# Rows of expert items gathered through DRAM scratch tensors in place of one-hot matmuls

### What does this kernel compute?

```python
def moe_ffn(hn, router, w_gate, w_up, w_down):
    t = hn.reshape(B * S, D)                      # 256 x 1024
    logits = (t @ router).astype(jnp.float32)
    vals, idx = lax.top_k(logits, TOP_K)          # TOP_K = 2
    w = jax.nn.softmax(vals, axis=-1)
    gate = jnp.sum(jax.nn.one_hot(idx, N_EXPERTS) * w[..., None], axis=1)
    y = jnp.zeros_like(t)
    for e in range(N_EXPERTS):                    # 8 experts, hidden width 3584
        y = y + gate[:, e:e + 1] * swiglu(t, w_gate[e], w_up[e], w_down[e])
    return y.reshape(B, S, D)
```

### What does the change do?

Two DRAM tensors of 11 x 128 rows are added, `routed` and `produced`. In the dense part of layer 0, 15 stores of a zeroed tile blank `routed` and the last four items of `produced`. After routing, GpSimd works out two row numbers for each token and writes `hn` to `routed` with four indirect DMAs. Each item after the first loads its 128 rows with one DMA (`load_x`) and TensorE transposes them. The result of each item but the last is copied to `y_out` by ScalarE and stored to `produced` (`store_y`); in the last item GpSimd reads it back with four indirect DMAs into `y_back`, and VectorE adds it to `h` with the softmax weights in four steps. The first item still takes its rows, and the last still puts its result back, with one-hot matmuls.

```diff
@@ -174,6 +174,11 @@
             steps["pool"] += 1
             ins.then_inc(pool_step, 1)
             nc.gpsimd.wait_ge(pool_step, steps["pool"])
+        routed = nc.dram_tensor("routed", (MAX_ITEMS, P, D), F32, kind="Internal").ap()
+        produced = nc.dram_tensor("produced", (MAX_ITEMS, P, D), F32, kind="Internal").ap()
+        zero_ready, zeroed = sem("zero_ready"), sem("zeroed")
+        N_ZEROED = 2 * MAX_ITEMS - (E - 1)
...
+            zero = sb("zero", [P, D], where=ph)
+            @block.gpsimd
+            def _(pool):
+                pool.wait_ge(h_added, 4)
+                nc.gpsimd.memset(zero[:], 0.0).then_inc(zero_ready, 1)
             @block.sync
             def _(sp):
+                blank = [routed[j] for j in range(MAX_ITEMS)]
+                blank += [produced[j] for j in range(E - 1, MAX_ITEMS)]
                 for c in range(C_FFN + RAW + AHEAD + 1, C_HG + RAW + AHEAD + 1):
                     load_chunk(c)
+                    if c >= C_FFN + 2 * RAW and blank:
+                        sp.wait_ge(zero_ready, 1)
+                        nc.sync.dma_start(blank.pop(), zero[:]).then_inc(zeroed, 16)
+                assert not blank
             @block.scalar
...
+            x_tok = sb("x_tok", [P, D], where=ph)
+            y_out = sb("y_out", [P, D], where=ph)
+            y_back = sb("y_back", [P, 2, TT, D], where=ph)
+            item_off = sb("item_off", [P, E], where=ph)
+            first_row = sb("first_row", [P, E], where=ph)
+            row_of = sb("row_of", [P, TT, E], where=ph)
+            row_sel = sb("row_sel", [P, TT, 2, E], where=ph)
+            row = sb("row", [P, TT, 2], U32, where=ph)
+            x_tok_loaded = sem("x_tok_loaded")
+            rows_written = sem("rows_written")
+            y_copied = sem("y_copied")
+            y_stored = sem("y_stored")
+            all_stored = sem("all_stored")
...
@@ -1627,12 +1657,28 @@
                                                                      k=2 if item[k][0] == "down" else 4),
                                       item_dram(k, e)).then_inc(raw_loaded[c % RAW], 16)
+                def load_x(i):
+                    sp.wait_ge(rows_written, 16 * 2 * TT)
+                    sp.wait_ge(gathered, 2 * i)
+                    nc.sync.dma_start(x_tok[:], routed[bass.ds(i, 1)].rearrange("e p n -> (e p) n")
+                                      ).then_inc(x_tok_loaded, 16)
+                def store_y(i):
+                    sp.wait_ge(y_copied, 2 * i + 2 + PRIMED)
+                    nc.sync.dma_start(produced[bass.ds(i, 1)].rearrange("e p n -> (e p) n"), y_out[:]
+                                      ).then_inc(y_stored, 16)
                 first = RAW + AHEAD + 1
                 with sp.Fori(0, E - 1) as i:
                     for k in range(first, PER_ITEM):
                         load(k, i, i)
+                        if k == 20:
+                            load_x(i + 1)
                     for k in range(first):
                         load(k, i + 1, i + 1)
+                    store_y(i)
                 for k in range(first, PER_ITEM):
...
@@ -1640,8 +1686,11 @@
                 with sp.If(n > E):
                     with sp.Fori(E, n) as i:
                         e = expert_on(sp, i)
+                        load_x(i)
                         for k in range(PER_ITEM):
                             load(k, i, e)
+                            if k == 12:
+                                store_y(i - 1)
                 for t in range(TT):
...
-                               allow_small_or_imprecise_dtypes=True).then_inc(moe_const, 1)
+                pool_link(nc.gpsimd.iota(iota_e[:], pattern=[[1, E]], base=0, channel_multiplier=0,
+                                         allow_small_or_imprecise_dtypes=True))
+                nc.gpsimd.tensor_scalar(first_row[:], iota_e[:], float(P), -1.0, ALU.mult, ALU.add
+                                        ).then_inc(moe_const, 1)
+                pool.wait_ge(plan_ready, 1)
+                pool_link(nc.gpsimd.tensor_tensor(item_off[:], rank[:], iota_e[:], ALU.subtract))
+                pool_link(nc.gpsimd.tensor_scalar(item_off[:], item_off[:], float(P), float((E - 2) * P),
+                                                  ALU.mult, ALU.add))
+                pool_link(nc.gpsimd.tensor_scalar(row_of[:], slot[:], float(P), None, ALU.is_gt))
+                by_t = [P, TT, E]
+                pool_link(nc.gpsimd.tensor_tensor(row_of[:], row_of[:],
+                                                  item_off[:, :].unsqueeze(1).broadcast_to(by_t), ALU.mult))
+                pool_link(nc.gpsimd.tensor_tensor(row_of[:], row_of[:], slot[:], ALU.add))
+                pool_link(nc.gpsimd.tensor_tensor(row_of[:], row_of[:],
+                                                  first_row[:, :].unsqueeze(1).broadcast_to(by_t), ALU.add))
+                for r in range(2):
+                    pool_link(nc.gpsimd.tensor_tensor(row_sel[:, :, r, :], sel[:, :, r, :], row_of[:], ALU.mult))
+                for s in (4, 2, 1):
+                    pool_link(nc.gpsimd.tensor_tensor(row_sel[:, :, :, 0:s], row_sel[:, :, :, 0:s],
+                                                      row_sel[:, :, :, s:2 * s], ALU.add))
+                pool_link(nc.gpsimd.tensor_copy(row[:], row_sel[:, :, :, 0:1].rearrange("p t r e -> p t (r e)")))
+                pool.wait_ge(zeroed, 16 * N_ZEROED)
+                for t in range(TT):
+                    for r in range(2):
+                        nc.gpsimd.indirect_dma_start(
+                            routed.rearrange("e p n -> (e p) n"),
+                            bass.IndirectOffsetOnAxis(row[:, t, r:r + 1], 0), hn[:, t, :], None
+                        ).then_inc(rows_written, 16)
+                last_item = last_item_on(pool)
+                pool.wait_ge(y_stored, 16 * last_item + 16)
+                pool.sem_inc(all_stored, 1)
+                pool.wait_ge(all_stored, 1)
+                for r in range(2):
+                    for t in range(TT):
+                        nc.gpsimd.indirect_dma_start(
+                            y_back[:, r, t, :], None, produced.rearrange("e p n -> (e p) n"),
+                            bass.IndirectOffsetOnAxis(row[:, t, r:r + 1], 0)).then_inc(y_back_loaded, 16)
...
+                act.sem_inc(y_copied, PRIMED)
+                act.sem_inc(y_stored, 16)
...
-                            act.wait_ge(onehotT_done, i + 1)
-                            act.wait_ge(scattered, 4 * i + PRIMED)
+                        elif k == 9 and last:
+                            act.wait_ge(onehotT_done, 1)
                             nc.scalar.activation(onehotT[:], bank[T_][:, 0:SEQ], ACT.Copy
                                                  ).then_inc(onehotT_ready, 1)
                         elif k == PER_ITEM - 2:
@@ -1724,8 +1811,15 @@
                                     act.wait_ge(y_done, i + 1)
                                 else:
                                     act.wait_ge(chunk_used, base + (C_MOE + PER_ITEM))
-                                nc.scalar.activation(y_hi[:, g * HALF:(g + 1) * HALF], bank[Y[g]][:, :], ACT.Copy
-                                                     ).then_inc(y_hi_ready, 1)
+                                part = slice(g * HALF, (g + 1) * HALF)
+                                if last:
+                                    nc.scalar.activation(y_hi[:, part], bank[Y[g]][:, :], ACT.Copy
+                                                         ).then_inc(y_hi_ready, 1)
+                                else:
+                                    if g == 0:
+                                        act.wait_ge(y_stored, 16 * i + 16)
+                                    nc.scalar.activation(y_out[:, part], bank[Y[g]][:, :], ACT.Copy
+                                                         ).then_inc(y_copied, 1)
                 with act.Fori(0, last_item) as i:
                     item_act(i, False)
...
@@ -1842,26 +1936,33 @@
                             hid_of(0)
                         elif k % 6 == 1 and k > 1 and k < PER_ITEM - 1:
                             hT_of(k // 6 - 1)
-                        elif k == 26 and not last:
-                            dve.wait_ge(onehotT_done, i + 1)
-                            dve.wait_ge(gathered, 2 * i + 2)
-                            onehot_of(i + 1, expert_on(dve, i + 1))
+                        elif k == 4 and last:
+                            dve.wait_ge(gathered, 2)
+                            onehot_of(i, expert_on(dve, i), 2)
+                        elif k in BACK and last:
+                            j = BACK.index(k)
+                            r, t = divmod(j, TT)
+                            dve.wait_ge(y_back_loaded, 16 * 2 * TT)
+                            if r:
+                                dve.wait_ge(combined, t + 1)
```

(104 more changed lines are left out.)

### What does the profiler show before the change?

The page is one execution under the profiler, slowest core; times in us unless marked ns, Lnnn a source line. Parts: engine busy times, 40 slices in busy tenths (PEclk is TensorE's granted clock), DMA queues, the critical chain, the costliest instruction groups (busy, mean ns, idle before and its releaser), DMA issues.

```text
span 1565.5 us, 19899 instructions
## 1 busy us (share of the span) xinstructions
PE 1520.1 (97%) x7210; PEld 1235.6 (79%) x7210; DVE 1181.7 (75%) x995; ACT 1006.5 (64%) x922; POOL 10.9 (1%) x52
## 2 busy tenths in 40 slices
PE   6889999999999899999999999999999999999997
PEld 6757888887987788878878878877887887887885
DVE  5576555545666688888888888888888888888887
ACT  5665444335564577777677767767767777776775
POOL 0000000000000000000000000000000000000000
PEclk9999999999999899999999999999999999999999
DMA  8314655555552399999989989989999998998993
GB/s 328 108 54 160 203 182 182 176 190 168 195 191 90 109 357 364 332 328 365 364 296 365 372 289 373 358 295 366 364 336 319 376 352 302 364 358 307 369 364 133
DMA packets 185198, 434.54 MB, mean 278 GB/s; under 512 B 10176, under 2 KB 10560, under 8 KB 184896
## 3 DMA queue, kind: packets, MB, share of 16 engines
q1 hardware_dynamic: 182208, 431.22, 77.1%
q10 hardware_dynamic: 2944, 2.70, 0.5%
HBM read 432.84 MB, written 1.05 MB: 277 GB/s over the span
## 4 chain that ended last, share of the span: by engine, by line
PE 90%; DVE 5%; ACT 2%; issue 1%; DMA 0%; DVEq 0%; ACTq 0%
PE bank L245 28%; PE bank L247 27%; PE bank L246 27%; DVE w_lo L210 2%; PE bank L1913 2%; PE bank L1946 2%; ACT w_hi L203 1%; PE bank L2009 1%; DVE h L1866 0%; DVE hnT_lo L331 0%; PE bank L1096 0%; PE bank L1510 0%; DVE hn L305 0%; DVE cqv L778 0%; PE bank L934 0%
## 5 line engine op out<-in xcount | busy, mean ns | idle before, releaser
L210 DVE TENSOR_TENSOR w_lo<-w_raw,w_hi 128x2048 fp32r<-128x2048 f32 (+1 forms) x407 | 928.1, 2288 | 259.3 <-ACT w_hi L203 258.4
L203 ACT ACTIVATE w_hi<-w_raw 128x2048 fp32r<-128x2048 f32 (+1 forms) x407 | 777.8, 1913 | 305.9 <-PE bank L247 303.8
L245 PE MATMUL bank<-w_hi,xT_hi 128*128 128x512 f32 x896 | 360.0, 402 | 3.0 <-DVE w_lo L210 2.2
L247 PE MATMUL bank<-w_hi,xT_lo 128*128 128x512 f32 x896 | 353.8, 395 | 0.0
L246 PE MATMUL bank<-w_lo,xT_hi 128*128 128x512 f32 x896 | 353.6, 395 | 0.0
L245 PEld LDWEIGHTS bank<-w_hi,xT_hi 128*128 128x128 f32 x896 | 168.1, 188 | 48.8 <-DVE w_lo L210 8.8
L247 PEld LDWEIGHTS bank<-w_hi,xT_lo 128*128 128x128 f32 x896 | 168.0, 187 | 40.9
L246 PEld LDWEIGHTS bank<-w_lo,xT_hi 128*128 128x128 f32 x896 | 168.2, 188 | 37.7
L245 PE MATMUL bank<-w_hi,hT_hi 128*128 128x512 f32 x448 | 178.9, 399 | 0.0
L246 PE MATMUL bank<-w_lo,hT_hi 128*128 128x512 f32 x448 | 177.0, 395 | 0.0
L247 PE MATMUL bank<-w_hi,hT_lo 128*128 128x512 f32 x448 | 176.8, 395 | 0.0
(11 more groups left out here) (280 smaller groups left out, 1308.4 us busy)
## 6 DMA issues: line engine op xcount, KB each, us to landing
w_raw<-in_moe_w_gate SPq DMA_DIRECT2D x112, 1024.0 KB, 6.4
w_raw<-in_moe_w_up SPq DMA_DIRECT2D x112, 1024.0 KB, 6.6
w_raw<-in_moe_w_down SPq DMA_DIRECT2D x112, 1024.0 KB, 6.3
w_raw<-in_hgrn_w_in SPq DMA_DIRECT2D x16, 1024.0 KB, 5.5
w_raw<-in_ffn_w_gate SPq DMA_DIRECT2D x14, 1024.0 KB, 5.1
w_raw<-in_ffn_w_up SPq DMA_DIRECT2D x14, 1024.0 KB, 5.1
w_raw<-in_ffn_w_down SPq DMA_DIRECT2D x14, 1024.0 KB, 4.9
w_raw<-in_mla_w_o SPq DMA_DIRECT2D x4, 1024.0 KB, 9.1
```

The source lines that it names most:

```text
L203: nc.scalar.activation(w_hi[:, c % SPLIT, 0:n], w_raw[:, c % RAW, 0:n], ACT.Copy).then_inc(hi_ready, 1)
L210: nc.vector.tensor_tensor(w_lo[:, c % SPLIT, 0:n], w_raw[:, c % RAW, 0:n], w_hi[:, c % SPLIT, 0:n].bitcast(F32), ALU.subtract).then_inc(lo ...
L245: nc.tensor.matmul(o, a[0], b[0], start=start, stop=False)
L247: return nc.tensor.matmul(o, a[1], b[0], start=False, stop=stop)
```

### What were the times without the change?

| | before |
|---|---|
| time, median of 3 runs (lowest to highest) | 1569.2 us (1567.36 to 1570.62) |
| profiled execution: its time, and its span | 1565.45 us, 1565.5 us |
| TensorE (PE) busy, whole span | 1520.1 us, 97% |
| VectorE (DVE) busy | 1181.7 us, 75% |
| ScalarE (ACT) busy | 1006.5 us, 64% |
| GpSimd (POOL) busy | 10.9 us, 1% |
| DMA moved | 434.54 MB, mean 278 GB/s |
| HBM read, written | 432.84 MB, 1.05 MB |
| expert loads of gate, up, down | 112 of 1 MB each, 6.3 to 6.6 us from issue to landing |
| chain that ended last | PE 90%, DVE 5%, ACT 2%, DMA 0% |

### What did the forecast say?

The prediction took TensorE, only just ahead of the DMA engines, to bound the expert part. It took 41 us of savings less 11 us of losses, 30 us off the median, for 1539 us, range 1525 to 1556 us.

### Faster or slower?

The kernel now needs 2.5% less time.

| | before | after |
|---|---|---|
| median (lowest to highest), 4 runs each | 1569.4 us (1567.4 to 1570.6) | 1529.5 us (1526.9 to 1533.6) |
| ratio after / before, 95% interval | | 0.9747 (0.9731 to 0.9764) |
| profiled execution: its time, and its span | 1565.45 us, 1565.5 us | 1533.62 us, 1531.8 us |

The change takes 39.8 us off the median. The profiled execution after is the slowest of its four, so the two profiles differ by less, 33.7 us.

A forecast was written before the change was run, and what follows sets the result against it.

The forecast's parts named there:

- TensorE as the limit, and the work it loses: Expert part: TensorE only just the limit; less gather, put-back and one-hot work saves 5.8 us an item, 41 us in all.
- Scratch traffic as a brake: Extra 1.05 MB an item on full DMA engines: 122.9 us at 367 GB/s; with boundary, 1.5 us an item lost.
- The boundary's own wait: At item boundaries, ScalarE's copies and table load may hold TensorE for most of a microsecond.
- The last item: Reading back and VectorE's four wide additions in the last item, with the `hn` scatter in the first, cost 1 us.
- Blanking in the dense part at no cost: The blanking stores fall in the dense part, where the DMA has room, and cost nothing.
- The way to the other side: In-order SyncE queue holds weight loads over 6 us an item, six buffers run dry, about 1580 us; chance of slower 0.09.

### Why was the prediction right, and where its size was off?

The forecast was 1539 us (1525 to 1556), 30 us off the median. Measured were 1529.5 us, 39.8 us off: within the range, and more than forecast.

- **TensorE as the limit, and the work it loses: right.** The main cause of the outcome is that the gather's 32 matmul records became eight transposes, and the put-back matmuls, their waits and the one-hot's transposes left TensorE at seven item boundaries. Items 2 to 7 take 122.27 us in place of 128.1 us, and that alone is 35.0 us. With only the results through DRAM the kernel took 1550.2 us, with only the rows 1551.1 us, against 1570.4 us: 20.2 and 19.3 us, which add up to the whole. The forecast priced the work and its waits at 5.8 us an item. By the traces they are a little more: the period fell by 5.83 us and still holds 0.57 us of idle time, so 6.4 us went, some 5.6 us of work and 0.8 us of old idle time.
- **Scratch traffic as a brake: the term that was mis-sized.** The forecast took 367 GB/s, the rate of windows whose DMA share was 1.0, as about what the engines can do, so that an item of 45.1 MB would need 122.9 us, and with the boundary it gave back 1.5 us an item, 10 us in all. But the rate in those windows was what TensorE asked for: between boundaries it took six chunks, 6.29 MB, every 17.2 us, which is 365 GB/s. The item of 127.6 us from which the forecast subtracted is 128.1 us in the trace of before, so even by its own rate the DMA would have held an item up by 0.6 us (122.9 against 122.3) and not by 1.1. With the change the items moved 369 GB/s without a wait for the DMA; with the scratch traffic doubled, 377 GB/s in the same 122.27 us; only at four times did it cost time, 15 us, and the rate stayed at 388 to 396 GB/s. The DMA part of the term was nothing: the work was priced at 41 us, and items 1 to 8 gave 38.9 us in the two traces, with the boundary's wait and the last item's losses already taken off. A row that the forecast itself rested on, 378 GB/s at a share of 1.01, already spoke against 367.
- **The boundary's own wait: right in kind and size.** It was put at most of a microsecond, from ScalarE's copies and table load; the trace has 0.57 us in each of items 2 to 7, behind two table loads of 1.28 us and a silu. These items had 0.8 us of idle time before, so on balance TensorE's idle time fell by 0.2 us an item; item 8 has no such wait.
- **The last item: right in kind, about half the size.** It loses the put-back of the item before, 3.0 us, and one microsecond was allowed for the reading back and the additions: 2 us less. It took 1.0 us less, so 2 us were given back and not one. TensorE waited three times for a difference that VectorE had begun late, 1.0 us in all, after additions of 1.28 us each. The timeline of after shows two of the additions and the waits behind them:

```profile
1437.61 1.28 DVE L1948 SCALAR_TENSOR_TENSOR h<-y_back,wts,h 128x1024 f32<-128x1024 f32 x1
...
1441.15 0.50 PE L250 MATMUL bank<-w_hi,hT_hi 128*128 128x512 f32 x1 [0.35 <-DVE w_lo L215]
...
1443.81 1.28 DVE L1948 SCALAR_TENSOR_TENSOR h<-y_back,wts,h 128x1024 f32<-128x1024 f32 x1
...
1447.35 0.50 PE L250 MATMUL bank<-w_hi,xT_hi 128*128 128x512 f32 x1 [0.33 <-DVE w_lo L215]
```

  The weights were late at that time too: the read-back by indirect DMA was issued from 1412.3 us on, and ScalarE waited 2.7 us for a chunk, until 1427.8 us. The share of each was not separated, and the other microsecond was not located.
- **Blanking in the dense part at no cost: right.** The 15 stores are issued between 167 and 248 us, and from the last matmul on `q_sb` (113.7 us before, 117.6 us after) to the first load of the recurrence's weights (333.4 and 337.3 us) both kernels take 219.7 us. The kernel with the rows alone, which blanks eleven items, reaches the first item at 536.4 us, before at 535.9 us.
- **The way to the other side, scratch traffic holding up the weights in an ordered queue, did not come about.** The row load takes 7.6 us and the result store 7.4 us from issue to landing, and either has most of an item to land. In items 1 to 7 no instruction of the trace waits for a DMA.

### What carries over to other kernels?

A DMA share of 1.0 was no ceiling here. If the engine that consumes the data does not wait, the GB/s beside it is the demand; to find the limit, look for a stretch where the rate rises while buffers catch up, or add traffic that nobody needs until the time moves. And when an engine is busy all of the time, small pieces of bookkeeping on it are paid in full, once per turn of the loop: 5.8 us in each turn of 128 us came to 2.5% of the kernel, and moving them to transfers was free as long as the DMA kept below its own limit.

### What did the runs show of the hardware?

One core alone on the chip held 377 GB/s through whole items without any wait for a DMA (scratch traffic doubled), and 388 to 396 GB/s at a share of 1.04 when more was asked of it (four times). The Trainium skill ("HBM Reference", Specifications (TRN2)) has an effective 358 GB/s per core, and adds that a core streaming alone gets well above that share, about 425 GB/s. The runs agree with the second: with the change the windows of items 1 to 7 are all above 358 GB/s (367 to 369), and the most that a window of one item showed, 396 GB/s, is below 425 GB/s.

The indirect DMAs landed about as fast as plain ones. By the DMA issues of after (KB each where given, then median us to landing), the median of four writes of 128 rows of 4 KB each was 8.0 us and of four reads 8.2 us, beside 7.6 and 7.4 us for the plain transfers of the same size:

```profile
x_tok<-routed SPq DMA_DIRECT2D x7, 512.0 KB, 7.6
produced<-y_out SPq DMA_DIRECT2D x7, 512.0 KB, 7.4
...
routed<-hn,row POOLq DMA_INDIRECT x4, 8.0
y_back<-produced,row POOLq DMA_INDIRECT x4, 8.2
```
